# Forty modulation steps of VectorE, one per gate through two FFNs of a two-layer diffusion backbone

**Profile.** One profiled execution on the slowest core, in us unless ns is written; L12 is line 12 of the kernel. 1 busy time (PEld: TensorE's weight loads), 2 busy tenths in 40 slices (PEclk: granted clock), 3 DMA queues, 4 the chain that ended last, 5 costly groups with the idle time before them and its releaser, 6 DMA issues.

```text
span 2073.2 us, 37686 instructions
## 1 busy us (share of the span) xinstructions
PE 1971.4 (95%) x15074; PEld 1677.4 (81%) x15074; DVE 1473.1 (71%) x2364; ACT 690.8 (33%) x1128; POOL 412.7 (20%) x345
## 2 busy tenths in 40 slices
PE   5999999998998999999899999998999999889997
PEld 3778778777977888888788888886889998779997
DVE  6968778758646976848998585357677777755555
ACT  4222222133344312222232122225555555434332
POOL 0220110134731221202413021140000000013113
PEclk9999999999999999999999999998999999989998
DMA  8465675657633454534535453222011111024553
GB/s 333 163 235 200 204 236 185 213 180 276 254 113 130 162 182 143 192 132 159 186 122 182 142 196 108 96 86 86 27 49 53 43 43 56 30 82 156 180 177 96
DMA packets 85637, 305.11 MB, mean 147 GB/s; under 512 B 9856, under 2 KB 21632, under 8 KB 76032
## 3 DMA queue, kind: packets, MB, share of 16 engines
q1 hardware_dynamic: 80896, 285.41, 40.0%
q0 software_dynamic: 2304, 9.44, 1.1%
q10 hardware_dynamic: 2304, 8.39, 1.0%
HBM read 275.94 MB, written 27.26 MB: 146 GB/s over the span
## 4 chain that ended last, share of the span: by engine, by line
PE 85%; DVE 8%; ACT 2%; issue 2%; DMA 1%; POOL 1%; SPq 1%; DVEq 0%; ACTq 0%; POOLq 0%
PE PS L242 38%; PE PS L223 6%; PE PS L224 6%; PE PS L225 6%; PE PS L1797 6%; PE PS L1784 6%; PE PS L232 4%; PE PS L1379 1%; DVE wlo L278 1%; PE PS L757 1%; DMA et<-in_mod_w 1%; PE PS L1211 1%; PE PS L1185 1%; POOL hidl L724 1%; PE PS L1995 1%
## 5 line engine op out<-in xcount | busy, mean ns | idle before, releaser
L278 DVE TENSOR_TENSOR wlo<-raw,whi 128x1024 fp32r<-128x1024 f32 x313 | 454.8, 1492 | 68.4 <-ACT whi L272 66.7
L242 PE MATMUL PS<-hh,whi 128*128 128x512 f32 (+1 forms) x1408 | 402.7, 368 | 9.1 <-ACT hh L381 7.9
L242 PE MATMUL PS<-hh,wlo 128*128 128x512 f32 (+1 forms) x1408 | 399.5, 365 | 0.0
L272 ACT ACTIVATE whi<-raw 128x1024 fp32r<-128x1024 f32 x300 | 301.5, 1052 | 294.0 <-PE PS L225 253.2
L242 PE MATMUL PS<-hl,whi 128*128 128x512 f32 (+1 forms) x1408 | 399.1, 365 | 0.0
L242 PEld LDWEIGHTS PS<-hh,whi 128*128 128x128 f32 x1408 | 254.1, 191 | 56.6 <-issue 12.0
L242 PEld LDWEIGHTS PS<-hh,wlo 128*128 128x128 f32 x1408 | 255.6, 191 | 42.2
L242 PEld LDWEIGHTS PS<-hl,whi 128*128 128x128 f32 x1408 | 255.3, 191 | 42.4 <-DVE hl L493 0.6
L223 PE MATMUL PS<-hidh,whi 128*128 128x512 f32 (+1 forms) x704 | 258.4, 367 | 9.7 <-POOL hidl L724 7.0
L224 PE MATMUL PS<-hidl,whi 128*128 128x512 f32 (+1 forms) x704 | 256.1, 364 | 0.0
L225 PE MATMUL PS<-hidh,wlo 128*128 128x512 f32 (+1 forms) x704 | 256.1, 364 | 0.0
(11 more groups left out here) (353 smaller groups left out, 2770.6 us busy)
## 6 DMA issues: line engine op xcount, KB each, us to landing
modw<-in_mod_w SPq DMA_DIRECT2D x66, 1024.0 KB, 5.0
raw<-in_w_gdn SPq DMA_DIRECT2D x32, 512.0 KB, 3.9
cxd<-cx POOLq DMA_DIRECT2D x16, 576.0 KB, 6.8
cxS<-cxd SPq DMA_DIRECT2D x8, 1152.0 KB, 6.0
raw<-in_w_f0p0a SPq DMA_DIRECT2D x16, 512.0 KB, 7.8
vwd<-vws ACTq DMA_DIRECT2D x16, 512.0 KB, 6.9
raw<-in_w_f0p1a SPq DMA_DIRECT2D x16, 512.0 KB, 5.4
raw<-in_w_glu SPq DMA_DIRECT2D x16, 512.0 KB, 4.3
```

The lines of the kernel that those rows point to most:

```text
L242: ended = pe.matmul(dst, of[:, slot, c:c + P], moving, start=first and of is whi and moving is xh, stop=last and moving is xl)
L272: act.activation(whi[:, s, c], raw[:, s, c], ACT.Copy).then_inc(whi_ready[half][s], 1)
L278: dve.tensor_tensor(wlo[:, s, c], raw[:, s, c], whi[:, s, c].bitcast(F32), ALU.subtract)\
```

**Timings so far.**

- time, median of 3 runs: 2074.53 us (2072.89 to 2074.91)
- the profiled execution: time, span: 2075.02 us, 2073.2 us
- TensorE busy: 1971.4 us, 95%
- VectorE busy: 1473.1 us, 71%
- ScalarE busy: 690.8 us, 33%
- GpSimd busy: 412.7 us, 20%
- chain that ended last: TensorE 85%, VectorE 8%
- the split, line 278, 313 times: 454.8 us, 1492 ns each
- a step's product, line 786, 160 times: 219.0 us, 1369 ns each
- mean granted clock of TensorE: 0.978

**Computes.**

```python
for i in range(2):
    mx = (silu(c) @ mod_w[i] + mod_b[i])       # 9 vectors of 1024, latent tokens
    mc = (silu(c_ctx) @ mod_w[i] + mod_b[i])   # the same for context tokens
    x = x + 0.5 * mx[2] * swiglu(ada_norm(x, norm_g[i, 0], mx[0], mx[1]), w13[i, 0], w2[i, 0])
    x = x + mx[5] * mixer(ada_norm(x, norm_g[i, 1], mx[3], mx[4]))
    x = x + 0.5 * mx[8] * swiglu(ada_norm(x, norm_g[i, 2], mx[6], mx[7]), w13[i, 1], w2[i, 1])
    # the context tokens alike, with mc
    # swiglu(h, w13, w2): a, b = split(h @ w13); (silu(a) * b) @ w2
```

**Modification.** The steps of VectorE are numbered through the 22 gates of the second FFN and the first 18 gates of the third, in order, and step n stands ahead of gate n. The last two steps of group 6 move from the updates of the second FFN's third part to the first two gates of the third FFN; the steps of groups 7 and 8 follow two gates later than before, so that the last two stand ahead of the first two gates of the third FFN's third part. The loads of the steps are issued with the weight blocks of the same gates. Further, the VectorE loops over the down-projections of the first two parts of both FFNs, and the issue loops of all their loads of down-projection weights, are rolled (a hardware loop), where they were written out; the gates of the third FFN's third part are written out where they were a hardware loop.

```diff
--- before.py
+++ after.py
@@ -70,7 +70,7 @@
 
 MS = 2
 MG = 2 * NMOD * KT // 16
-MODS_IN = {(0, 0): 1, (0, 1): 2, (0, 2): 3, (1, 0): 4, (1, 1): 5, (1, 2): 6, (2, 0): 7, (2, 1): 8}
+MODS_IN = {(0, 0): 1, (0, 1): 2, (0, 2): 3}
 
 
 def vector_kind(v):
@@ -91,10 +91,10 @@
 PE_GROUPS = 4
 
 
-def mods_where(f, p):
-
-    g = MODS_IN.get((f, p))
-    return g is not None and g >= PE_GROUPS
+def step_on_dve(f, p, j):
+
+    n = FT * (f - 1) + PARTS[p][0] + j
+    return divmod(KT * PE_GROUPS + n, KT) if f in (1, 2) and n < KT * (MG - PE_GROUPS) else None
 
 
 CONSTS = ["mean", "one", "eye", "tri0", "tri1", "strict0", "strict1", "blocks", "joins", "m16"]
@@ -543,7 +543,7 @@
             made = pieces_before(NORM_OF_FFN[f], ("ffn", "gdn"))
             for p, (t0, t1) in enumerate(PARTS):
                 a, b, n = f"f{f}p{p}a", f"f{f}p{p}b", t1 - t0
-                g, hosts = (None, 0) if mods_where(f, p) else mods_after(f, p)
+                g, hosts = mods_after(f, p)
                 pairs = FT // 2 * f + t0 // 2
 
                 def up_tile(i, s, k, meets_norm):
@@ -657,8 +657,8 @@
                 pairs = FT // 2 * f + t0 // 2
 
                 def gate(i, s):
-                    if mods_where(f, p):
-                        mods_dve(dve, g, 2 * i + s)
+                    if f in (1, 2) and step_on_dve(f, p, 2 * i + s):
+                        mods_dve(dve, *step_on_dve(f, p, 2 * i + s))
                     if f == 0:
                         tables_first_dve(dve, BASE[a] + 2 * i + s)
                     dve.wait_ge(sil_ready[s], pairs + i + 1)
@@ -667,7 +667,7 @@
                         tables_dve(dve, BASE[a] + 2 * i + s)
 
                 def update(i, s):
-                    if not mods_where(f, p) and g and (i, s) == ((0, 0) if hosts == KT else (1, 0)):
+                    if g and (i, s) == ((0, 0) if hosts == KT else (1, 0)):
                         mods_take(dve, g)
                     if p == 0 and g and (i, s) == (0, 0):
                         dve.wait_ge(mods_ready, mods_done(layer, n_, 2))
@@ -678,8 +678,6 @@
                         square_last(dve, NORM_BEHIND_FFN[f], 0)
                     if f == 0:
                         tables_first_dve(dve, BASE[b] + 2 * i + s)
-                    if mods_where(f, p) and s == 0 and hosts + i < KT:
-                        mods_dve(dve, g, hosts + i)
                     dve.wait_ge(blk_done[s], 1 + BASE[b] // 2 + i + 1)
                     add_to_x(dve, layer, n_, 4 * i + 2 * s + 1, c0, 5, None).then_inc(x_ready[1], 1)
                     if last_slot:
@@ -687,7 +685,7 @@
                     if f == 0:
                         tables_dve(dve, BASE[b] + 2 * i + s)
 
-                blocks(dve, a, split_lo, gate, g, p == 0 and f > 0)
+                blocks(dve, a, split_lo, gate, g or f in (1, 2), p == 0 and f > 0)
                 if p == 0 and not g:
                     dve.wait_ge(mods_ready, mods_done(layer, n_, 2))
                 blocks(dve, b, split_lo, update, g or p == len(PARTS) - 1)
@@ -2447,10 +2445,6 @@
             def load_both(name, g, k0, end):
 
                 for j in range(COUNT[name]):
-                    if name == "f1p0a" and j == 2:
-                        for q in range(2):
-                            sp.wait_ge(x_ready[q], 1 + X_BEFORE[2])
-                        sp.dma_start(cb[:, :, :], A["cb"]).then_inc(cb_in, 16)
                     if BASE[name] + j:
                         load_block(sp, name, j)
                     if k0 + j < end:
@@ -2484,6 +2478,15 @@
                     for dst, src in ((gwa[:, :, :], A["g_w"]), (convw[:, :, :, :], A["g_conv"]), (gpar[:, :, :], A["g_par"]), (gng[:, :], A["g_ng"])):
                         sp.dma_start(dst, src).then_inc(gp_in, 16)
                     load_blocks(sp, name, 1)
+                elif name[:2] in ("f1", "f2") and name[4] == "a":
+                    for j in range(COUNT[name]):
+                        if name == "f1p0a" and j == 2:
+                            for q in range(2):
+                                sp.wait_ge(x_ready[q], 1 + X_BEFORE[2])
+                            sp.dma_start(cb[:, :, :], A["cb"]).then_inc(cb_in, 16)
+                        load_block(sp, name, j)
+                        if step_on_dve(int(name[1]), int(name[3]), j):
+                            load_mods(*step_on_dve(int(name[1]), int(name[3]), j))
                 elif name[0] == "f" and mods_after(int(name[1]), int(name[3]))[0]:
                     g, hosts = mods_after(int(name[1]), int(name[3]))
                     load_both(name, g, 0 if name[4] == "a" else hosts, hosts if name[4] == "a" else KT)
```

**Predicted.** TensorE was taken to bound the kernel where the change acts. Removing two steps takes 38.50 - 34.23 = 4.27 us off with nothing added, 2074.53 - 4.27 = 2070.26; predicted 2070.2 us, 8 in 10 between 2068.6 and 2072.2.

**Effect.** Change in run time: -0.25%.

The changed kernel takes 2069.76 us (median of 19 runs, 2064.34 to 2073.86) against 2073.73 us (19 runs, 2069.49 to 2076.8) on the same chips: ratio 0.9975, interval 0.9968 to 0.9983, or 5.2 us less by the ratio. The two medians lie 3.97 us apart and the two means 4.59 us, so that the size is known to a microsecond or so and no better. The profiled execution took 2068.97 us at a span of 2067.2 us. A second comparison of the same kernel, with ten runs of it, gave 0.9992 (0.9980 to 1.0003). Each comparison weighted by one over the square of its interval, the two give 0.9980, with about 0.0006 to either side: 4.1 us less, 2.9 to 5.4. That is a middle between two values that lie further apart than their intervals let one expect: 0.9980 is inside the first interval and just at the edge of the second.

A forecast was written before the change was run, and what follows sets the result against it.

The forecast's parts named there:

- a sum of 4.27 us off: Second FFN's last down-projection, last gate to last square: 38.50 us falls to 34.23 us, with nothing added elsewhere.
- what is left costs what the third FFN's twin costs: Without the two steps, the second FFN's last down-projection takes the 34.23 us of the third FFN's, at the same width.
- the rolled loops are free: In four earlier down-projections, rolled VectorE loops cost a few tenths of a us per slot, which should hide behind TensorE.
- the third FFN's third part has room for two steps: At its first two gates: VectorE idles 6.02 us before a gate there, so a step of 5.5 us fits.
- The forecast rival: Rolled loops make updates late by about 0.4 us in 16 slots, 6.4 us, giving 2076.7 us; no separate chance stated.
- The 0.4 us per slot: Lateness of updates in the rolled down-projection loops, assumed for 16 slots in the strongest case against the gain.
- The step that failed: Second FFN's last down-projection: all of 38.50 - 34.23 = 4.27 us is on the path and comes off.
- VectorE falls behind: Second FFN's last down-projection: slots of about 8.2 us, third block's odd update only at 1025.68, TensorE waits 2.3 us.

**Why the prediction was right in its mechanism, and where its size went wrong.**

The prediction said 2070.2 us (2068.6 to 2072.2), by a sum of 4.27 us off. The measured median is 2069.76 us, at a ratio of 0.9975 (0.9968 to 0.9983), which is 5.2 us off; a second comparison gave 0.9992 (0.9980 to 1.0003), 1.7 us off. Together they give about 4.1 us. A kernel with one of the two steps back where it does no harm, measured beside the second one, stood at 0.9982 (0.9970 to 0.9994), 3.7 us off.

**The main cause.** The last down-projection of the second FFN had no room on VectorE for the second of the two steps that stood between its updates of x. TensorE waited 2.3 us for an update there, and now it does not: from last gate to last square that part takes 34.24 us in place of 38.50 us. With these two steps alone put back into the changed kernel, and the rolled loops and the later steps kept as changed, the time is that of the kernel before (ratio 1.0005, 0.9995 to 1.0015), and the wait is 2.3 us again.

**That what is left costs what the third FFN's twin costs: right.** It was read from the same part of the third FFN, which had no step: 34.23 us from last gate to last square. The changed kernel took 34.24 and 34.26 us in two traces. A third trace, of a kernel with a step put back into the first block and no wait of TensorE for x, took 34.24 us as well.

**That the rolled loops are free, and that the third FFN's third part has room for two steps: right.** The kernel before with the rolled loops alone stands at 0.9999 (0.9989 to 1.0008). The two gates that got a step still wait 2.85 and 0.31 us for ScalarE, and the 310.1 us of the third FFN did not change. The forecast rival, 6.4 us lost in 16 slots, did not come: VectorE waits 2.13 and 4.56 us for TensorE ahead of the updates in a rolled loop, so a late update there has room. The 0.4 us per slot that it reckoned with was a guess that no run shows.

**The step that failed: the whole 38.50 - 34.23 = 4.27 us was counted as a fixed price.** The two steps cost 2.9 us in one execution and 4.3 us in two others. With both steps back one execution took 37.12 us for the stretch, with the same wait of 2.3 us and a granted clock of 1.00: 2.88 us above the changed kernel. The other 1.4 us were a half-rate stretch after the wait, at 1.2 GHz: matmuls start 0.43 us apart there against 0.23 us at 2.4 GHz, and the mean granted clock over the stretch was 0.96 in the kernel before and in the one with rolled loops alone. So the term is 2.9 to 4.3 us by the execution, and the prediction took its upper end from one trace. How often the slow clock comes is open: it followed a wait of 2.3 us in two traces of three, and in a fourth a wait of 2.84 us. The Trainium skill ("TensorE: Matmul & The Clock Gate", section "What's actually happening") says that the same kernel sees a different number of slow matmuls at its start from run to run, as the window that the chip watches runs on its own. The traces show such a spread after a wait in the midst of the kernel: 38.50 and 38.49 us against 37.12 us.

**Whether the first comparison's 5.2 us needs a cause of its own.** It does not: its interval reaches from 3.5 to 6.6 us, and the medians of the same runs lie 3.97 us apart. Its two profiled executions differ by 6.0 us in span, of which 4.26 us are the stretch above and 1.21 us the one behind it up to the next gate, 25.27 us against 24.06 us. That second difference is no effect of the change: a second trace of the changed kernel took 24.95 us for it, and one with a step in the first block and no wait of TensorE for x 24.92 us. The 0.5 us left of the 6.0 us are a sum of plus and minus elsewhere, whose cause is open. Runs of one kernel spread over some 7 to 11 us (2064.34 us at a mean clock of 0.981 and 2073.86 us at 0.975 are the ends of the changed kernel's). With 19 runs the change was told from nothing, with 10 runs it was not (0.9980 to 1.0003), and neither tells 4 us from 5.

**Why the second step and not the first.** The prediction said only that VectorE falls behind. The runs show how. In this down-projection TensorE fills a PSUM bank in about 4.1 us (in the changed kernel the odd updates, which wait for it, come 8.2 us apart). It needs the odd bank back two banks, some 8.2 us, after the even one is full. In between VectorE must do an update of 0.9 us, a step and another update. In the first block the step spans 1001.40 to 1007.30, 5.9 us: the time from even to odd update is 6.86 us, with the odd update itself it is 7.7 us, and TensorE doesn't wait. In the third block the same work takes 1019.19 to 1026.26, 7.1 us, since its products take 1.52, 1.94, 2.20 and 1.28 us: from update to update it is 8.01 us, 8.9 us with the odd update, and TensorE waits 1.1 us with this one step alone. With the first step ahead of it, the third block's even update comes 22.40 us after the last gate in place of 21.30 us, and the wait becomes 2.3 us.

**What draws the products out.** The long ones are those that run beside GpSimd's squares and sums of x for the norm behind (1019.90 to 1023.85 in the third block). It holds for all 160 products of the kernel before: the 144 that no GpSimd instruction overlaps take 1.27 to 1.29 us, and of the 16 that one overlaps, the 15 that begin while it runs take 1.53 to 2.32 us, and the one that began ahead of GpSimd's square takes 1.28 us. In the changed kernel 149 have no such neighbour and take 1.27 to 1.29 us, and 11 begin while GpSimd works and take 2.3 us; that VectorE's total fell by 2.5 us is the time of the four products that were drawn out in the two blocks. No trace here, of the eight, has an exception. The Trainium skill ("SBUF — State Buffer", section "Who interferes with whom") says that a VectorE instruction with two inputs in SBUF contends with a GpSimd instruction that reads SBUF. The traces agree. A run without GpSimd's work was not made, so this rests on which products are long.

**The place between the updates was not the fault.** With both steps behind the odd updates the stretch took 42.55 us, longer than with them in between, and the kernel 1.0023 (1.0011 to 1.0036) of the time before. The first block's step, free between the updates, costs 4.7 us behind the odd one: it holds up the split and the updates of the second block, and TensorE waits 2.84 us and then runs at half rate for about 3.4 us. The third block's step then delays the split and both updates of the last block, and the norm starts from the last update: 3.6 us more. Between the updates VectorE waits up to 3.24 us for TensorE anyway in the changed kernel; behind the odd one the next block's split is due.

**What to carry to other kernels.**

Work that an engine takes in as a guest is free up to the slack of the slot that hosts it, so reckon the slack slot by slot and place by place in the slot, with the durations that the guest has in that slot: the same step took 5.9 us in one block and 7.1 us two blocks later, and only the later one made TensorE wait; and the first, moved behind the odd update, cost 4.7 us. Where the program has a twin stage without the guest, its length in the same trace forecasts the stage after the change (34.23 us forecast, 34.24 us measured). Of the length that a wait costs, split off what is slow clock behind it, since that part comes in some executions and not in others, and look at a second trace before a difference of a microsecond is given a cause.

**What the runs showed of the hardware.**

- After the same wait of 2.3 us TensorE ran on at half rate for some 3 us in two executions (stretches of 38.50 and 38.49 us, at 0.96) and at full rate in a third (37.12 us, 1.00). After a wait of 2.84 us it did so in one execution, from about 1018.6 to 1022.0 us at a clock of 0.51, and after one of 1.1 us it kept 1.00.
- The stretch from the last square to the next gate, with the norm's gap and 92 matmuls, took 24.06 us at 0.93 once, and 24.9 to 25.3 us at 0.86 or 0.87 in six other executions, with and without a wait for x ahead of it; with both steps behind the odd updates it was 26.20 us at 0.77.
- A product of 128x1024 in float32 with reduction takes 1.28 us on VectorE, and 1.5 to 2.3 us where it begins while GpSimd works on x or on the hidden tiles (15 of the 160 products of the kernel before, and none of the others).
- Hardware loops in place of written-out code in four down-projections changed nothing that could be measured: 309.15 us against 309.07 us in the second FFN, and 310.11 us in both in the third.
